# The experts' TensorE program cut into pages of 254 instruction slots that end in hinted branches

## The chip, the cores and the metric

The kernel runs on one core of a Trainium2 chip. The metric is the device time in microseconds of one execution. [...] The program of the experts' stage is fully unrolled, so its TensorE stream is more than a hundred thousand instructions long.

## What is computed

The reference is one inference step of a small trunk layer: 1024 latent and 128 prompt tokens of width 1024 go through adaptive normalisation, one input projection, an RWKV mixer and a neighbourhood attention side by side, an output projection, and then sixteen experts, each of which picks its own tokens. The change touches the experts alone, whose core is this:

```python
def expert_choice_ffn(h, router, e_gate, e_up, e_down):
    b, t, _ = h.shape
    cap = EC_FACTOR * t // N_EXPERTS
    aff = jax.nn.softmax(jnp.einsum('btd,de->bte', h, router).astype(jnp.float32), axis=-1)
    gate, idx = lax.top_k(jnp.swapaxes(aff, 1, 2), cap)
    bidx = jnp.arange(b)[:, None, None]
    xe = h[bidx, idx]
    hid = jax.nn.silu(jnp.einsum('becd,edf->becf', xe, e_gate)) * jnp.einsum('becd,edf->becf', xe, e_up)
    ye = jnp.einsum('becf,efd->becd', hid, e_down) * gate[..., None].astype(h.dtype)
    return jnp.zeros_like(h).at[bidx, idx].add(ye)
```

An expert takes 128 latent and 16 prompt tokens, so 144 columns (TOK); its three weight matrices are 1024 by 2816 and are all in fp32.

## The kernel before

The stages head, rwkv, attention, output, topk and experts follow one another with a barrier between them. The experts' stage begins near 1480 us and lasts to the end.

In `experts` (from line 2250) the inner width of 2816 is walked in steps of 256 columns: 11 steps for an expert (ND), 176 steps in all (N), counted by n. For each step SyncE loads 1 MB of gate weights, 1 MB of up weights (into the tile e_wgu, four buffers) and 1 MB of down weights (e_wd, six buffers), at lines 2359 to 2363. Each load waits until TensorE has released the buffer.

TensorE's program is written in the order in which it is to run. The gate and up products use a seven-product scheme over half blocks: `product(n, g, q)` for q from 0 to 6 and g for gate and up, each 8 calls of `matmul` with 72 moving columns (line 2508). Two calls in a row use the two halves of 64 output rows. A call in fp32 becomes two weight loads and two matmul instructions, so four instruction slots. The down products of step n, 16 units of two calls with 144 columns (`down`, line 2533), are dealt out between the products of the steps two later by the due times of `due`, so that one unit follows each 8 product calls. `turned` (line 2449) transposes a 128 by 128 block by a matmul with the identity; `token`, `prompt_token`, `output` and `prompt_output` use it and are put at q of 3 by `between`. `wait_ge` calls stand in front of the products (lines 2587 to 2594) and in front of the first down unit of a step (lines 2526 and 2527).

VectorE forms the sums of weight blocks that the scheme wants, mixes the products and multiplies the hidden values; ScalarE does the copy of the first product and the sigmoid; GpSimd gathers and scatters tokens by indirect DMA. None of this is touched.

No branch stands in TensorE's program of the stage before the change: the instructions lie one behind the other in memory from the stage's begin to its end.

Of the kernel before, what the change touches and what calls it, by code (L numbers as in the profile page):

```python
# [106 lines left out]
class Link:  # L107
# [17 lines left out]
    def leave(self, times):  # L125
        assert self.count == self.per, (self.sem, self.count)
        self.base, self.count = self.start + times * self.per, 0

def rows_view(ap, n, row=0):  # L130
# [2119 lines left out]
def experts(K, A):  # L2250
# [6 lines left out]
    nc = K.nc  # L2257
# [4 lines left out]
    WG, WD = 4, 6  # L2262
# [16 lines left out]
    with ctx:  # L2279
# [24 lines left out]
        g_in = [sem(f"gate_up_in{i}") for i in range(WG)]  # L2304
        d_in = [sem(f"down_in{i}") for i in range(WD)]
# [3 lines left out]
        ts_ok, ws_ok, wsum_ok = sem("token_chain"), sem("weight_chain"), sem("weight_sums")  # L2309
# [38 lines left out]
        with nc.Block() as block:  # L2348
# [92 lines left out]

            @block.tensor
            def _(pe):
                def turned(b, out, src, n=P):

                    for c in CS:
                        if c.start < n:
                            c = slice(c.start, min(c.stop, n))
                            last = nc.tensor.matmul(bank[b][c, out], src[:, c], K.ident[:, :], start=True, stop=True)  # L2449
                    return last  # L2450

                def token(e, h):

                    if h == 0:
                        pe.wait_ge(x_in, 16 * e + 16)
                        if e >= 2:
                            pe.wait_ge(s_ok, 2 * e - 2)
                        if e == GROUP[0][1]:
                            pe.wait_ge(xp_ok, 4)
                        for g, (first_e, last_e) in enumerate(GROUP):  # L2460
                            if e == last_e + 1:
                                pe.wait_ge(sp_ok, 2 * g + 2)
                    elif e:
                        pe.wait_ge(xa_ok, e + 1)
                    for k in range(HALF):
                        at = h * HALF + k
                        last = turned(3 if e or h == 0 else 2, slice(k * P, (k + 1) * P), xe[:, at * P:(at + 1) * P])
                    last.then_inc(x_ps if h else xh_ps, 1)

                def prompt_token(g, h):  # L2470

                    if h == 0:
                        pe.wait_ge(xp_in, 16 * g + 16)
                        if g:
                            pe.wait_ge(s_ok, 2 * GROUP[0][1] - 2)
                    elif g:
                        pe.wait_ge(xp_ok, 2 * g + 1)
                    for k in range(HALF):
                        at = h * HALF + k
                        last = turned(3 if g else h, slice(k * P, (k + 1) * P), xp[:, at * P:(at + 1) * P])  # L2480
                    last.then_inc(xp_ps, 1)

                def prompt_output(g, h):

                    if h == 0:
                        pe.wait_ge(yc_ok, GROUP[g][1])
                        pe.wait_ge(xp_ok, 2 * len(GROUP))
                        pe.wait_ge(s_ok, 2 * GROUP[g][1])
                    else:
                        pe.wait_ge(sp_ok, 2 * g + 1)  # L2490
                    n = (GROUP[g][1] - GROUP[g][0]) * CAPP
                    for k in range(HALF):
                        last = turned(3, slice(k * P, (k + 1) * P), ypT[:, h * HALF + k, :], n)
                    last.then_inc(yp_ps, 1)

                def product(n, g, q):

                    s = n % WG
                    x, xs, ws, w = xT[n // ND % 2], xsum[n // ND % 2], wsum[n % 2], wgu[s][:, g, :, :]
                    k1, k2, f1, f2 = slice(0, HALF), slice(HALF, KD), slice(0, P), slice(P, 2 * P)  # L2500
                    t1, t2 = slice(0, HT), slice(HT, TOK)
                    a = (w[:, k1, f1], w[:, k2, f1], ws[:, 1, g, :, :], w[:, k1, f2], ws[:, 0, g, :, :],
                         ws[:, 2, g, :, :], w[:, k2, f2])[q]
                    b = (x[:, k1, t1], x[:, k2, t1], xs[:, 1, :, :], xs[:, 0, :, :], xs[:, 3, :, :], x[:, k2, t2],
                         xs[:, 2, :, :])[q]
                    for k in range(HALF):
                        for c in CS:
                            last = nc.tensor.matmul(bank[4 + 2 * (n % 2) + g][c, q * HT:(q + 1) * HT], a[:, k, c], b[:, k, :],  # L2508
                                                    start=(k == 0), stop=(k == HALF - 1))
                    return last  # L2510

                def up(n, i):

                    f, k = divmod(i, KD)
                    for h, c in enumerate(CS):
                        last = nc.tensor.matmul(bank[5 + 2 * (n % 2)][c, f * TOK:(f + 1) * TOK],
                                                wgu[n % WG][:, 1, k, f * P + h * CH:f * P + (h + 1) * CH],
                                                xT[n // ND % 2][:, k, :], start=(k == 0), stop=(k == KD - 1))
                    return last

                def down(i):
                    n, r = divmod(i, UNITS)
                    e, j = divmod(n, ND)
                    b, k = divmod(r, KD)
                    if r == 0:
                        pe.wait_ge(d_in[n % WD], 16 * (n // WD + 1))
                        pe.wait_ge(hid_ok, n + 1)
                        if j == 0 and e:
                            pe.wait_ge(ya_ok, e)
                            pe.wait_ge(yv_ok, e)  # L2530
                    at = (k % PER_BANK) * TOK
                    for h, c in enumerate(CS):
                        last = nc.tensor.matmul(bank[k // PER_BANK][c, at:at + TOK],  # L2533
                                                wd[n % WD][:, b, k * P + h * CH:k * P + (h + 1) * CH],
                                                hid[n % 2][:, b, :], start=(j == 0 and b == 0 and k % PER_BANK == 0),
                                                stop=(j == ND - 1 and b == DUO - 1), skip_group_check=True)
                    if r == UNITS - 1:
                        last.then_inc(used, 1)
# [8 lines left out]
                def output(e, h):  # L2547

                    if h == 0:
                        pe.wait_ge(ya_ok, e + 1)  # L2550
                        pe.wait_ge(yv_ok, e + 1)
                        if e < LASTE:
                            pe.wait_ge(xv_ok, e + 2)
                    elif e < LASTE:
                        pe.wait_ge(s_ok, 2 * e + 1)
                    for k in range(HALF):
                        last = turned(3 + (h if e == LASTE else 0), slice(k * P, (k + 1) * P), yT[:, h * HALF + k, 0:CAP])
                    last.then_inc(y_ps, 1)

                def output_last_prompt(k):  # L2560

                    last = nc.tensor.transpose(bank[5 + k // HALF][0:CAPP, (k % HALF) * P:(k % HALF + 1) * P],
                                               yT[:, k, CAP:TOK], K.ident[:, :])
                    if k % HALF == HALF - 1:
                        last.then_inc(yp_ps, 1)
# [18 lines left out]
                for n in range(N):  # L2584
                    e, j = divmod(n, ND)
                    if j == 0:
                        pe.wait_ge(xa_ok, e + 1)
                        pe.wait_ge(xs_ok, e + 1)
                    pe.wait_ge(g_in[n % WG], 32 * (n // WG + 1))
                    if n >= 2:  # L2590
                        pe.wait_ge(hid_ok, n - 1)
                    for q in range(QS):
                        if q == 2:
                            pe.wait_ge(wsum_ok, n + 1)
                        last = product(n, 0, q)
                        if mats(n) == 2:
                            done = downs(done, STEPS * n + 2 * q)
# [9 lines left out]
                done = downs(done, due(N * UNITS))  # L2607
                for h in range(2):
                    output(NE - 1, h)
                pe.wait_ge(sp_ok, 4)  # L2610
                for k in range(KD):
                    output_last_prompt(k)
                pe.wait_ge(pick_ok, 3)
                for h in range(2):
                    pe.wait_ge(sp_ok, 2 * len(GROUP) + h + 1)
                    nc.tensor.matmul(bank[h][:, :], pick[:, :], yp[0:CAPP, h * 512:(h + 1) * 512],
                                     start=True, stop=True).then_inc(pick_ps, 1)

# [350 lines left out]
```

## Time and profile before

| what | value |
|---|---|
| runs before the change, three | 3656.52, 3657.77, 3664.26 us |
| median | 3657.77 us |
| the profiled execution: its own time | 3664.57 us |
| the profiled execution: span of its instructions | 3662.8 us |
| mean granted TensorE clock | 0.98 |
| instructions in the profile | 154096 |
| TensorE, matmuls | busy 3345.7 us, 91% |
| VectorE | busy 2133.3 us, 58% |
| ScalarE | busy 764.4 us, 21% |
| GpSimd | busy 384.6 us, 10% |
| DMA traffic | 670.98 MB, 183 GB/s over the span |

The span is what the profile's rows add up to; the execution's own time is 1.8 us longer, for what lies around it. "PE" is TensorE's matmul side and "PEld" its weight loads, which run beside the matmuls.
### The profile page before, as it was taken

What the parts mean: (1) busy time and instruction counts of PE and PEld (TensorE: products, weight loads), DVE (VectorE), ACT (ScalarE), POOL (GpSimd) and SP (SyncE); (2) the same over time, 40 slices, a digit from 0 to 9 for tenths busy, and PEclk for the clock granted to TensorE, in tenths of its full rate; (3) what the DMA queues carried; (4) which work ended last, traced back from release to release, by engine and by line L of the source; (5) the groups of instructions that cost most, each with busy time, mean ns of one, the idle gap of its engine ahead of it and who ended that gap; (6) DMA issues with size and microseconds to landing.
All of it is one profiled execution on the core that took longest, in us unless ns stands there. A gap on an engine that the chain in (4) does not pass through costs nothing.

```text
span 3662.8 us, 154096 instructions
## 1 busy us (share of the span) xinstructions
PE 3345.7 (91%) x72354; PEld 2883.5 (79%) x72354; DVE 2133.3 (58%) x3890; ACT 764.4 (21%) x1815; POOL 384.6 (10%) x536
## 2 busy tenths in 40 slices
PE   7989898998999986699999999999999999999998
PEld 3575767666555543599999999999999999999997
DVE  3567566665344445556566566565656565665655
ACT  3434344443344432000000000000000000000002
POOL 0142415243211000000000000000001000000001
PEclk9999999999999987799999999999999999999999
DMA  8200000000311131878778777777778777877775
GB/s 348 70 5 9 18 9 17 10 14 4 101 32 26 42 110 58 304 258 282 264 276 276 267 280 264 275 271 267 267 268 281 263 270 271 284 269 266 270 269 191
DMA packets 500361, 670.98 MB, mean 183 GB/s; under 512 B 31598, under 2 KB 438406, under 8 KB 496654
## 3 DMA queue, kind: packets, MB, share of 16 engines
q1 hardware_dynamic: 494030, 641.74, 49.8%
q0 software_dynamic: 5520, 19.34, 2.5%
q8 instruction: 568, 9.31, 1.0%
q14 instruction: 67, 0.55, 0.0%
q10 hardware_dynamic: 176, 0.05, 0.0%
HBM read 631.68 MB, written 28.30 MB: 180 GB/s over the span
## 4 chain that ended last, share of the span: by engine, by line
PE 56%; issue 3%; DVE 0%; DMA 0%; ACT 0%; DVEq 0%; POOLq 0%
PE banks L2508 34%; PE banks L2533 20%; PE banks L2449 2%; DMA e_xe<-scratch_h2d,idx 0%; DVE e_wgu L2812 0%; DVE e_wgu L2881 0%; DVE e_xe L2870 0%; DVE e_wsum L2720 0%; DVE e_wsum L2725 0%; DVE e_wgu L2715 0%; ACT e_xp L2648 0%; ACT e_xT L2648 0%; DVE e_wsum L2710 0%; DVE e_ye L2783 0%; DVE e_xpT L2729 0%
## 5 line engine op out<-in xcount | busy, mean ns | idle before, releaser
L2533 PE MATMUL banks<-e_hid,e_wd 128*64 128x144 f32 x11264 | 1273.1, 287 | 21.2 <-issue 18.1
L2533 PEld LDWEIGHTS banks<-e_hid,e_wd 128*64 128x64 f32 x11264 | 768.5, 137 | 32.9 <-issue 32.5
L2508 PE MATMUL banks<-e_xsum,e_wgu 128*64 128x72 f32 x11264 | 524.6, 227 | 32.2 <-issue 31.7
L2508 PE MATMUL banks<-e_xsum,e_wsum 128*64 128x72 f32 x11264 | 525.9, 227 | 25.9 <-issue 23.8
L2508 PEld LDWEIGHTS banks<-e_xsum,e_wgu 128*64 128x64 f32 x11264 | 499.4, 138 | 36.4 <-issue 35.8
L2508 PEld LDWEIGHTS banks<-e_xsum,e_wsum 128*64 128x64 f32 x11264 | 501.3, 137 | 31.3 <-issue 29.0
L2508 PE MATMUL banks<-e_xT,e_wgu 128*64 128x72 f32 x11264 | 515.5, 227 | 10.7 <-issue 10.5
L2743 DVE TENSOR_TENSOR e_gu<-e_first,banks 128x288 f32<-128x288 f32 x176 | 80.0, 455 | 762.3 <-ACT e_first L2629 565.3
L2508 PEld LDWEIGHTS banks<-e_xT,e_wgu 128*64 128x64 f32 x11264 | 496.6, 137 | 13.6 <-issue 13.6
L2629 ACT ACTIVATE e_first<-banks 128x144 f32<-128x144 f32 x176 | 51.1, 290 | 1518.7 <-PE banks L2508 1518.7
L2508 PE MATMUL banks<-e_xT,e_wsum 128*64 128x72 f32 x5632 | 263.0, 227 | 22.7 <-issue 22.3
L2508 PEld LDWEIGHTS banks<-e_xT,e_wsum 128*64 128x64 f32 x5632 | 247.4, 137 | 28.5 <-issue 28.4
L2725 DVE TENSOR_TENSOR e_wsum<-e_wgu,e_wsum 128x1024 f32<-128x1024 f32 x176 | 215.5, 1224 | 5.5
L2710 DVE TENSOR_TENSOR e_wsum<-e_wgu 128x1024 f32<-128x1024 f32 x176 | 214.5, 1219 | 3.2 <-DMA e_wgu<-in_e_up 3.2
L2720 DVE TENSOR_TENSOR e_wsum<-e_wgu 128x1024 f32<-128x1024 f32 x176 | 214.5, 1219 | 0.1
L2715 DVE TENSOR_TENSOR e_wgu<-e_wgu 128x1024 f32<-128x1024 f32 x176 | 214.4, 1218 | 0.1
L606 PE MATMUL banks<-hT_x,wblk 128*128 128x512 f32 (+1 forms) x624 | 212.7, 496 | 0.0
L606 PEld LDWEIGHTS banks<-hT_x,wblk 128*128 128x128 f32 x624 | 102.6, 192 | 100.3 <-issue 98.7
L1398 DVE TENSOR_TENSOR r_TW<-r_TW,banks 128x256 f32<-128x256 f32 (+1 forms) x360 | 129.4, 392 | 81.0 <-PE banks L830 76.9
L1377 DVE TENSOR_TENSOR r_X<-banks,level 128x128 f32<-128x128 f32 x360 | 98.0, 289 | 100.4 <-PE banks L809 96.4
L2431 POOL DMA_INDIRECT scratch_ffn<-e_ye,idx x15 | 23.8, 1583 | 1262.2 <-DVE e_ye L2783 1262.2
L809 PE MATMUL banks<-r_TW,r_M 64*64 64x64 f32 x2880 | 122.9, 229 | 27.0 <-ACT r_TW L1069 18.0
(401 smaller groups left out, 4750.1 us busy)
## 6 DMA issues: line engine op xcount, KB each, us to landing
e_wgu<-in_e_gate SPq DMA_DIRECT2D x176, 1024.0 KB, 5.4
e_wgu<-in_e_up SPq DMA_DIRECT2D x176, 1024.0 KB, 8.7
e_wd<-in_e_down SPq DMA_DIRECT2D x176, 1024.0 KB
h_wmod<-in_w_mod SPq DMA_DIRECT2D x24, 1024.0 KB, 15.3
wblk<-in_w_in SPq DMA_DIRECT2D x22, 512.0 KB, 21.7
h_x<-in_x_sample SPq DMA_DIRECT2D x8, 512.0 KB, 6.9
wo<-in_w_out SPq DMA_DIRECT2D x2, 2048.0 KB, 12.0
scratch_ffn<-hT_x SPq DMA_DIRECT2D x8, 512.0 KB, 5.1
```

What stands on the lines that cost most here:

```text
L606: last = nc.tensor.matmul(bank[first + c][:, 0:n], wblk[buf][:, kc, :], K.hT[:, kc, at:at + n], start=(kc == 0), stop=(kc == KD - 1))
L809: last = nc.tensor.matmul(bank[4 + d][HS[h], i * CH:(i + 1) * CH], M[g % 3][f, d, i, 0, 0:CH], TW[g % 2][f, d, 0, i, :], start=True, stop= ...
L1377: V.tensor_tensor(X[:, d, :, :], bank[4 + d][:, 0:P].rearrange("p (i t) -> p i t", t=CH), K.level[:, d, lev, :].unsqueeze(1).broadcast_to( ...
L1398: V.tensor_tensor(tw, tw, both, ALU.add).then_inc(tw_ok, 1)
L2449: last = nc.tensor.matmul(bank[b][c, out], src[:, c], K.ident[:, :], start=True, stop=True)
L2508: last = nc.tensor.matmul(bank[4 + 2 * (n % 2) + g][c, q * HT:(q + 1) * HT], a[:, k, c], b[:, k, :], start=(k == 0), stop=(k == HALF - 1))
L2533: last = nc.tensor.matmul(bank[k // PER_BANK][c, at:at + TOK], wd[n % WD][:, b, k * P + h * CH:k * P + (h + 1) * CH], hid[n % 2][:, b, :], ...
L2710: V.tensor_tensor(weight_sum(n, 0), a11, a21, ALU.subtract).then_inc(ws_ok, 1)
L2715: V.tensor_tensor(a21, a21, a22, ALU.add).then_inc(ws_ok, 1)
L2720: V.tensor_tensor(weight_sum(n, 1), a21, a11, ALU.subtract).then_inc(ws_ok, 1)
L2725: V.tensor_tensor(weight_sum(n, 2), a12, weight_sum(n, 1), ALU.subtract).then_inc(wsum_ok, 1)
L2743: V.tensor_tensor(gu[:, 0:m, 0:4:3, :], first[:, 0:m, :].unsqueeze(2).broadcast_to([P, m, 2, HT]), blocks(1, 2), ALU.add).then_inc(mix_ok, 1)
```

## The change

A class `Pages` counts the instruction slots that the experts' TensorE program uses. At the start it asks for an address at a multiple of 256 slots and branches there. [...] Branch and hint are the two slots that 254 leaves of 256. A matmul call is counted as four slots and a wait as one. The target of each branch is the block that comes next in the program's order. Nothing else is changed: the matmuls, their order, the waits, the other engines and all DMAs are as before.

```diff
+class Pages:
+    SLOTS = 254
+
+    def __init__(self, nc, eng, name):
+        self.nc, self.eng, self.name, self.pages, self.used = nc, eng, name, 0, 0
+        eng.addr_align(256, offset=0, max_nops=0)
+        eng.br(name + "0")
+        nc.switch_bb(name + "0")
+        self.hint = eng.mark_branch_hint_location()
+
+    def take(self, slots):
+
+        if self.used + slots > self.SLOTS:
+            self.pages, self.used = self.pages + 1, 0
+            self.eng.br(self.name + str(self.pages)).branch_hint(self.hint)
+            self.nc.switch_bb(self.name + str(self.pages))
+            self.hint = self.eng.mark_branch_hint_location()
+        self.used += slots
...
             def _(pe):
+                pages = Pages(nc, pe, "e_page")
+
+                def wait(sem, value):
+                    pages.take(1)
+                    pe.wait_ge(sem, value)
+
                 def turned(b, out, src, n=P):
 
                     for c in CS:
                         if c.start < n:
                             c = slice(c.start, min(c.stop, n))
+                            pages.take(4)
                             last = nc.tensor.matmul(bank[b][c, out], src[:, c], K.ident[:, :], start=True, stop=True)
...
                     for k in range(HALF):
+                        pages.take(8)
                         for c in CS:
                             last = nc.tensor.matmul(bank[4 + 2 * (n % 2) + g][c, q * HT:(q + 1) * HT], a[:, k, c], b[:, k, :],
                                                     start=(k == 0), stop=(k == HALF - 1))
...
                     if r == 0:
-                        pe.wait_ge(d_in[n % WD], 16 * (n // WD + 1))
-                        pe.wait_ge(hid_ok, n + 1)
+                        wait(d_in[n % WD], 16 * (n // WD + 1))
+                        wait(hid_ok, n + 1)
...
                     at = (k % PER_BANK) * TOK
+                    pages.take(8)
                     for h, c in enumerate(CS):
```

All other `pe.wait_ge` calls of the stage become `wait` in the same way, the transposes of the last prompt rows take four slots each, and so do the two matmuls that pick them.

## Rows read from the trace of the kernel before

**Rows 1.** The page's head and its first part, busy time by engine.
```profile
span 3662.8 us, 154096 instructions
PE 3345.7 (91%) x72354; PEld 2883.5 (79%) x72354; DVE 2133.3 (58%) x3890; ACT 764.4 (21%) x1815; POOL 384.6 (10%) x536
```

**Rows 2.** The page's chain of waits: share of the span by engine.
```profile
PE 56%; issue 3%; DVE 0%; DMA 0%; ACT 0%; DVEq 0%; POOLq 0%
```

**Rows 3.** The page's DMA queues: packets, MB, share.
```profile
q8 instruction: 568, 9.31, 1.0%
```

**Rows 4.** Windows: length, PE, PEld, DVE, ACT, POOL busy, PEclk, DMA share, GB/s.
```profile
1600.00:2000.00 400.00, 382.28 (x9788) 376.74 (x9785) 245.74 (x366) 28.98 (x76) 7.78 (x6) 1.00 0.79 273
...
3200.00:3600.00 400.00, 376.78 (x9604) 371.60 (x9602) 239.51 (x355) 27.48 (x73) 13.21 (x10) 1.00 0.78 268
```

**Rows 5.** Waits, whole experts' stage (1475 to 3663 us): total us, times, longest.
```profile
PE banks L2508 <- issue: 88.3, 106, 3.7
...
PE banks L2533 <- issue: 18.1, 28, 1.9
...
PE banks L2449 <- issue: 3.2, 3, 1.2
```

**Rows 6.** Waits of PE, 1600 to 3600 us.
```profile
PE banks L2508 <- issue: 76.0, 98, 2.6
PE banks L2533 <- issue: 16.6, 26, 1.9
```

**Rows 7.** Timeline of PE, 2480 to 2500 us: start, us, group [idle before].
```profile
2480.88 0.41 PE L2533 MATMUL banks<-e_hid,e_wd 128*64 128x144 f32 x2
2482.15 0.58 PE L2533 MATMUL banks<-e_hid,e_wd 128*64 128x144 f32 x5 [0.87 <-issue]
...
2488.16 0.66 PE L2508 MATMUL banks<-e_xT,e_wsum 128*64 128x72 f32 x14 [0.46 <-issue]
```

**Rows 8.** DMA queues, 2482.2 to 2485.8 us, the one row that there is.
```profile
q1 hardware_dynamic: 1298, 1.42, 109.8%
```

**Rows 9.** DMA queues, 2485.8 to 2486.0 us.
```profile
q8 instruction: 1, 0.02, 27.6%
```

**Rows 10.** DMA queues, 2488.2 to 2489.2 us, the one row that there is.
```profile
q1 hardware_dynamic: 27, 0.09, 23.1%
```

**Rows 11.** DMA queues, 2489.2 to 2490.3 us.
```profile
q8 instruction: 1, 0.02, 5.7%
```

**Rows 12.** DMA queues, 1620 to 3600 us.
```profile
q8 instruction: 377, 6.18, 1.2%
```

**Rows 13.** Timeline of PE, 2507.4 to 2509.7 us, three groups on end.
```profile
2507.45 0.72 PE L2508 MATMUL banks<-e_xsum,e_wsum 128*64 128x72 f32 x16
2507.95 0.47 PE L2533 MATMUL banks<-e_hid,e_wd 128*64 128x144 f32 x4
2508.19 0.72 PE L2508 MATMUL banks<-e_xsum,e_wgu 128*64 128x72 f32 x16
```

**Rows 14.** DMA queues, 800 to 860 us, in the rwkv stage.
```profile
DMA packets 18, 0.28 MB, mean 5 GB/s; under 512 B 0, under 2 KB 0, under 8 KB 0
...
q8 instruction: 16, 0.26, 2.0%
```

**Rows 15.** Line 2527, 2476 to 2477 us: the wait ahead of a down unit.
```profile
L2527 PEldq EVENT_SEMAPHORE  x1: 51/51/51, 2476.4 to 2476.4; - x1
```

**Rows 16.** Timeline of PE, 2475.9 to 2477 us: that down unit's matmuls.
```profile
2476.91 0.29 PE L2533 MATMUL banks<-e_hid,e_wd 128*64 128x144 f32 x2
```

**Rows 17.** Lines 544 and 2190: branches and semaphore instructions by engine, duration ns.
```profile
L544 SPq EVENT_SEMAPHORE  x1: 17/17/17, 918.7 to 918.7; - x1
...
L544 PEldq EVENT_SEMAPHORE  x1: 51/51/51, 918.7 to 918.7; - x1
...
L2190 POOLq COMPARE_BRANCH  x1: 33/33/33, 1440.0 to 1440.0; - x1
...
L2190 DVEq COMPARE_BRANCH  x1: 53/53/53, 1479.8 to 1479.8; - x1
```

More of the change, by code:

```diff
@@ L2454, in token @@
                     if h == 0:
-                        pe.wait_ge(x_in, 16 * e + 16)
+                        wait(x_in, 16 * e + 16)
                         if e >= 2:
-                            pe.wait_ge(s_ok, 2 * e - 2)
+                            wait(s_ok, 2 * e - 2)
                         if e == GROUP[0][1]:
-                            pe.wait_ge(xp_ok, 4)
+                            wait(xp_ok, 4)
                         for g, (first_e, last_e) in enumerate(GROUP):
                             if e == last_e + 1:
-                                pe.wait_ge(sp_ok, 2 * g + 2)
+                                wait(sp_ok, 2 * g + 2)
                     elif e:
-                        pe.wait_ge(xa_ok, e + 1)
+                        wait(xa_ok, e + 1)
                     for k in range(HALF):
@@ L2472, in prompt_token @@
                     if h == 0:
-                        pe.wait_ge(xp_in, 16 * g + 16)
+                        wait(xp_in, 16 * g + 16)
                         if g:
-                            pe.wait_ge(s_ok, 2 * GROUP[0][1] - 2)
+                            wait(s_ok, 2 * GROUP[0][1] - 2)
                     elif g:
-                        pe.wait_ge(xp_ok, 2 * g + 1)
+                        wait(xp_ok, 2 * g + 1)
                     for k in range(HALF):
@@ L2485, in prompt_output @@
                     if h == 0:
-                        pe.wait_ge(yc_ok, GROUP[g][1])
-                        pe.wait_ge(xp_ok, 2 * len(GROUP))
-                        pe.wait_ge(s_ok, 2 * GROUP[g][1])
+                        wait(yc_ok, GROUP[g][1])
+                        wait(xp_ok, 2 * len(GROUP))
+                        wait(s_ok, 2 * GROUP[g][1])
                     else:
-                        pe.wait_ge(sp_ok, 2 * g + 1)
+                        wait(sp_ok, 2 * g + 1)
                     n = (GROUP[g][1] - GROUP[g][0]) * CAPP
@@ L2525, in down @@
                     if r == 0:
-                        pe.wait_ge(d_in[n % WD], 16 * (n // WD + 1))
-                        pe.wait_ge(hid_ok, n + 1)
+                        wait(d_in[n % WD], 16 * (n // WD + 1))
+                        wait(hid_ok, n + 1)
                         if j == 0 and e:
-                            pe.wait_ge(ya_ok, e)
-                            pe.wait_ge(yv_ok, e)
+                            wait(ya_ok, e)
+                            wait(yv_ok, e)
                     at = (k % PER_BANK) * TOK
+                    pages.take(8)
                     for h, c in enumerate(CS):
@@ L2549, in output @@
                     if h == 0:
-                        pe.wait_ge(ya_ok, e + 1)
-                        pe.wait_ge(yv_ok, e + 1)
+                        wait(ya_ok, e + 1)
+                        wait(yv_ok, e + 1)
                         if e < LASTE:
-                            pe.wait_ge(xv_ok, e + 2)
+                            wait(xv_ok, e + 2)
                     elif e < LASTE:
-                        pe.wait_ge(s_ok, 2 * e + 1)
+                        wait(s_ok, 2 * e + 1)
                     for k in range(HALF):
@@ L2560, in output_last_prompt @@
                 def output_last_prompt(k):
+                    pages.take(4)
                     last = nc.tensor.transpose(bank[5 + k // HALF][0:CAPP, (k % HALF) * P:(k % HALF + 1) * P],
@@ L2586, in _ @@
                     if j == 0:
-                        pe.wait_ge(xa_ok, e + 1)
-                        pe.wait_ge(xs_ok, e + 1)
-                    pe.wait_ge(g_in[n % WG], 32 * (n // WG + 1))
+                        wait(xa_ok, e + 1)
+                        wait(xs_ok, e + 1)
+                    wait(g_in[n % WG], 32 * (n // WG + 1))
                     if n >= 2:
-                        pe.wait_ge(hid_ok, n - 1)
+                        wait(hid_ok, n - 1)
                     for q in range(QS):
                         if q == 2:
-                            pe.wait_ge(wsum_ok, n + 1)
+                            wait(wsum_ok, n + 1)
                         last = product(n, 0, q)
@@ L2609, in _ @@
                     output(NE - 1, h)
-                pe.wait_ge(sp_ok, 4)
+                wait(sp_ok, 4)
                 for k in range(KD):
                     output_last_prompt(k)
-                pe.wait_ge(pick_ok, 3)
+                wait(pick_ok, 3)
                 for h in range(2):
-                    pe.wait_ge(sp_ok, 2 * len(GROUP) + h + 1)
+                    wait(sp_ok, 2 * len(GROUP) + h + 1)
+                    pages.take(4)
                     nc.tensor.matmul(bank[h][:, :], pick[:, :], yp[0:CAPP, h * 512:(h + 1) * 512],
```

## The prediction

> **What bounds the kernel now.** I read the head of the page first: TensorE's matmuls are busy for 91% of the span, VectorE for 58% [rows 1]. Then the windows of the experts' stage: in 400 us PE is busy for 377 to 382 us at a granted clock of 1.00, and the DMA engines for 0.78 to 0.79 [rows 4]. So TensorE bounds the stage, and some 20 us in 400 are lost on it. The chain of waits has 3% "issue" [rows 2]: not a wait for an engine or a load. The waits give the size: 88.3, 18.1 and 3.2 us, 109.6 us of idle matmul time in 137 pieces over the whole stage [rows 5]; between 1600 and 3600 us it is 92.6 us in 124 pieces in its two large rows [rows 6]. A piece is 0.80 us on average.
>
> What is missing in these pieces is the instructions themselves. Queue q8 brought 568 packets [rows 3]; the two TensorE rows count 144,708 instructions [rows 1], with a few hundred waits, which over 256 is 568. So the stream comes in packets of 256 instructions, one for each, and none is brought twice. In the busy stretch there are 377 packets in 1980 us [rows 12], one each 5.25 us. The cadence without a stall is read from the timeline: 16 product and 4 down matmuls from 2507.45 to 2508.19 us, 0.74 us for 40 slots with their weight loads, 18.6 ns a slot [rows 13]. 256 slots are 4.8 us at that.
>
> When is a packet fetched? At 2482.15 us PE resumes after an idle piece and so has just crossed a border [rows 7]. Until 2485.8 us only weight data moves, on all engines' time [rows 8]; then one packet of q8 starts [rows 9]; and at 2488.16 us PE resumes from the next idle piece [rows 7], 2.4 us behind the packet's start. The third time the DMA engines are all but quiet (0.23 busy), and the packet starts between 2489.2 and 2490.3 us, 1.0 us or little more behind the crossing [rows 10, 11]. So the fetch of the next page is asked for when the sequencer enters the present one; it starts 1.0 us later on quiet DMA engines and 3.7 us later behind a burst of weights, and is usable 2.4 us after that. Entering to usable takes 3.4 to 6.1 us, against 4.8 us for a page's work. The late ones are the idle pieces. In the rwkv stage, with 5 GB/s of DMA, 16 packets come in 60 us, one each 3.75 us [rows 14], near the 3.4 us floor.
>
> The sequencer runs ahead of PE: the wait in front of a down unit is at 2476.4 us, its matmuls at 2476.91 us [rows 15, 16]. That lead of some 0.45 us hides what the sequencer alone does, except behind an idle piece, where the queue is empty.
>
> **The change part by part.** The sum stands against the profiled execution, 3664.6 us with a span of 3662.8; the median of the runs is 3657.8, so I move the result down by 7.
>
> Slots and pages. A step has 112 product calls and 32 down calls, 576 slots; 176 steps are 101,376. Transposes and prompt rows are 586 calls, 2,344 slots; the waits are 1,065. That is 104,785 slots, 409 pages before. By the order of the code a page closes with 247 to 254 slots used, 250.4 on average: 419 pages. With hint and branch a page is 249 to 256 slots, up to seven short of a border; I take it that blocks are laid on the borders as the change says. A page on time costs only its slots, so nothing here. A late page ends by the fetch's clock, not its own work, and now carries 5.6 slots less: 5.6 x 18.6 ns = 0.10 us for each of 137 late pages, 14 us. Of ten more pages a third are late with 0.8 us each, 3 us. Pages that were just on time become late by as little, 3 us.
>
> Hint and branch. No row has a branch or a hint on TensorE. Below stand the compare-and-branch rows, 33 ns on POOL and 53 ns on DVE; a semaphore instruction is 51 ns on PE and 17 ns on SP [rows 17], so PE's sequencer may want up to three times as long: my estimate is 0.13 us for the branch and 0.05 us for the hint. On the 282 pages on time this lies within the lead of 0.45 us (cover gone: 0.18 us each, 51 us). On the late ones the branch waits for the page and comes after it, with an empty queue: 137 x 0.18 = 25 us. The ends: 0.05 us for both (7 us), since some instruction must run, and for the upper end all the lead used up, 0.45 us (62 us). I take 0.18 as nearest to the rows.
>
> [...]
>
> Time of the fetch. The hint is the first instruction of a page, and the fetch of the next page is already asked for on entering a page: 1.0 us to the packet's start on quiet engines is what the queue itself seems to want. [...] What makes packets late is the weights' burst on the DMA engines, and that is unchanged. I take a gain of nothing. Ends: all idle pieces gone, 109.6 us, with up to 0.15 us more for each piece as a matmul's modelled end overlaps it, so 130 us; on the other side a second packet or a fetch begun only at the branch (below).
>
> [...]
>
> One DMA queue, SyncE's and POOL's programs and all waits stay as they are; buffers are released as late as TensorE is, and VectorE at 58% has room. Sum: 14 + 3 + 3 + 25 = 45 us, so 3664.6 + 45 - 7 = 3703 us.
>
> **The rivals.** *Main case, mild loss,* chance 0.48: own range from 3675 (branch at 0.05 us) to 3765 us (0.45 us for each late page, with 20 us more for pages that this makes late).
>
> *The hint gets the page earlier,* 0.22. [...]
>
> *Nothing happens,* 0.15. Each branch leads to the block behind it; a back end may drop it, and then hint and page are empty; or the terms cancel: 3651 to 3665 us.
>
> *The branch costs a fetch,* 0.15: slower on another scale. Either hint and own prefetch bring the same block twice: a packet is busy 5.7% of 16 engines in 1.1 us, 1.0 us [rows 11], so each of 137 late pages, and up to all 419, is 1.0 us later, 3800 to 4080 us. Or entering by a branch finds nothing fetched ahead: 419 times 3.4 us less the lead of 0.45 us, less the 130 us lost now, is 1,100 us, so 4,760 us. For it: no row shows a prefetch behind a taken branch. Against: the target is the next block, which is being fetched anyway. [...]
>
> [...]
>
> **How the numbers follow.** The likeliest case gives 3703 us. About 0.2% (7 us) is what a measurement of this kernel tells from no change. Faster takes 0.22, same 0.15, slower the mild and the costly case, 0.63. For eight in ten the range takes in the mild case, no change and most of the faster one, and ends where the double packet begins to cost: 3540 to 3790 us. What is left out is the branch that fetches, and the last of the gain.
>
> **What would show it.** In the changed profile q8 should have some ten packets more, 578; about 820 to 980 would be double fetches. Idle "issue" time of PE should grow from 109.6 us to about 150 us in 140 to 170 pieces; near nothing would be the faster rival. The packet's start behind an idle piece should stay at 1.0 to 3.7 us. The cadence of 0.74 us for 40 slots should stay on pages on time; a gap of 0.1 to 0.2 us at every border would say that the lead doesn't cover the branch. If instructions and packets are as before, the change did nothing. I am wrong if PE's idle time falls, or if a packet starts earlier than 1.0 us behind its border.

## The result, and the profile after

The changed kernel takes 3711.48 us (median of four runs, 3707.28 to 3714.12) against 3657.14 us before: 1.0144 times as long, with a 95% interval of 1.0127 to 1.0162. That is 54 us more; the forecast was 3703 us, and its likeliest case is what happened. The profiled execution took 3707.28 us, its span is 3705.6 us.

The head of the page, its q8 row and its chain, as in [rows 1 to 3]:

```profile
span 3705.6 us, 154933 instructions
...
PE 3337.3 (90%) x72354; PEld 2874.5 (78%) x72354; DVE 2132.6 (58%) x3890; ACT 765.3 (21%) x1815; POOL 388.9 (10%) x536
...
q8 instruction: 581, 9.52, 1.0%
...
PE 55%; issue 4%; DVE 0%; DMA 0%; ACT 0%; DVEq 0%; POOLq 0%
```

There are 837 instructions more in the trace: 419 branches and 418 hints. The instruction queue brought 581 packets, 13 more than in [rows 3]. No page was fetched twice. "Issue" in the chain is 4% of the span, 3% before. Laid end to end, the 419 pages with their branches and hints (251 slots on average) would fill 411 packets, some four more than before; with 13 more, each page has become a packet of its own: one packet starts between the ends of any two branches that follow each other, 417 times in 417. The granted clock is 1.00 in the busy stretch, as in [rows 4]; the window from 2000 to 2400 us:

```profile
2000.00:2400.00 400.00, 371.36 (x9500) 364.70 (x9497) 236.78 (x353) 28.56 (x75) 6.72 (x5) 1.00 0.76 263
```

The waits of PE over the whole experts' stage, to be held against [rows 5]:

```profile
PE banks L2538 <- issue: 126.4, 149, 3.4
...
PE banks L2565 <- issue: 34.4, 38, 1.7
...
PE banks L2478 <- issue: 3.7, 6, 0.7
```

Idle time for want of instructions is 164.5 us in 193 pieces, where it was 109.6 us in 137. The difference is 55 us. The two profiled executions are only 42.8 us apart in span, because the stage's first product matmul stands at 1498.51 us before and at 1492.97 us after; from there to the end it is 48 us. The idle time covers that, and as a measure of the loss it is some 7 us too large: PE's busy time at the head of the page is 8 us less than in [rows 1]. None of PE's waits for a load or an engine grew by more than 0.5 us.

The branches at the pages' ends (L146) and the hints at the begin of the pages behind them (L148), in the whole stage (min/median/max in ns):

```profile
L146 PEldq COMPARE_BRANCH  x418: 302/477/2477, 1494.3 to 3688.4; - x140
...
L148 PEldq BRANCH_PREFETCH_HINT  x417: 31/36/36, 1494.7 to 3675.5; - x139
```

The minimum, 0.30 us, I take for the branch itself, and what is above it for waiting for the page: the 175 branches between 1620 and 3500 us that last over 0.6 us end 2.36 us behind their page's packet's start at the median, nine in ten between 2.33 and 2.40 us. By that, over half of the branches come before their page does: the median is 0.48 us, and 64% of those between 1620 and 3500 us last over 0.32 us.

One late page, first in the timeline of PE (start, us, group, idle before), then the branch and the hint in it:

```profile
2456.53 0.43 PE L2538 MATMUL banks<-e_xsum,e_wgu 128*64 128x72 f32 x8
2457.66 0.46 PE L2538 MATMUL banks<-e_xsum,e_wgu 128*64 128x72 f32 x7 [0.69 <-issue]
```

```profile
L146 PEldq COMPARE_BRANCH  x1: 1441/1441/1441, 2456.1 to 2456.1; - x1
```

```profile
L148 PEldq BRANCH_PREFETCH_HINT  x1: 36/36/36, 2457.6 to 2457.6; - x1
```

The sequencer reaches the branch at 2456.1 us and is held there for 1.44 us. PE works on until 2456.96 us, stands idle for 0.69 us, and resumes at 2457.66 us, behind branch and hint. The q8 packets around it, by windows of the DMA queues: one between 2455.1 and 2455.2 us, none between 2455.2 and 2458.2 us, and the next between 2458.2 and 2458.3 us:

```profile
q8 instruction: 1, 0.02, 58.9%
```

```profile
q1 hardware_dynamic: 181, 0.68, 56.3%
```

```profile
q8 instruction: 1, 0.02, 63.2%
```

From the packet's start to PE's resuming it is 2.5 us here. Over the pages between 1620 and 3500 us that lost more than 0.3 us, the median is 2.52 us, and it was 2.34 us in the kernel before. That difference of 0.18 us is what branch and hint add to a late page. The next packet again starts only after the page is entered: here 0.7 us behind the branch's end, and over the pages between 1620 and 3500 us never less than 0.65 us behind it. The sections below take up when.

Two things can be counted in the traces. In the kernel before, 121 of the 122 gaps over 0.35 us between PE's starts (1620 to 3500 us) lie at the same place, or one slot beside it, when the slots are counted modulo 256: the idle pieces do sit on the packets' borders. And in the changed kernel PE takes exactly 16 more weight loads with their matmuls between the branch's start and the gap, in 157 of 166 late pages. So TensorE's sequencer is 16 matmuls ahead; at 0.037 us each [rows 13] that is a lead of 0.6 us by this estimate.

### The profile page after: what moved, and what is told of

It reads as the page before. It is cut to its first block, busy times and chain, and to the rows that moved or that the text cites. A ratio compares the mean times of both kernels' runs of the same rounds, so it can differ in the third digit from the quotient of the medians.

```text
span 3705.6 us, 154933 instructions
## 1 busy us (share of the span) xinstructions
PE 3337.3 (90%) x72354; PEld 2874.5 (78%) x72354; DVE 2132.6 (58%) x3890; ACT 765.3 (21%) x1815; POOL 388.9 (10%) x536
## 4 chain that ended last, share of the span: by engine, by line
PE 55%; issue 4%; DVE 0%; DMA 0%; ACT 0%; DVEq 0%; POOLq 0%
PE banks L2538 34%; PE banks L2565 19%; PE banks L2478 2%; DMA e_xe<-scratch_h2d,idx 0%; DVE e_wgu L2846 0%; DVE e_wgu L2915 0%; DVE e_xe L2904 0%; DVE e_wsum L2754 0%; DVE e_wsum L2759 0%; DVE e_wgu L2749 0%; ACT e_xp L2682 0%; ACT e_xT L2682 0%; DVE e_wsum L2744 0%; DVE e_ye L2817 0%; DVE e_xpT L2763 0%
## 5 line engine op out<-in xcount | busy, mean ns | idle before, releaser
L2565 PE MATMUL banks<-e_hid,e_wd 128*64 128x144 f32 x11264 | 1119.9, 287 | 36.8 <-issue 34.4
L2565 PEld LDWEIGHTS banks<-e_hid,e_wd 128*64 128x64 f32 x11264 | 621.6, 137 | 43.7 <-issue 43.5
L2538 PE MATMUL banks<-e_xsum,e_wsum 128*64 128x72 f32 x11264 | 488.0, 227 | 47.8 <-issue 45.9
L2538 PE MATMUL banks<-e_xsum,e_wgu 128*64 128x72 f32 x11264 | 484.4, 227 | 37.5 <-issue 37.4
L2538 PEld LDWEIGHTS banks<-e_xsum,e_wsum 128*64 128x64 f32 x11264 | 459.8, 137 | 56.0 <-issue 53.9
L2538 PEld LDWEIGHTS banks<-e_xsum,e_wgu 128*64 128x64 f32 x11264 | 456.5, 137 | 46.6 <-issue 46.5
L2538 PE MATMUL banks<-e_xT,e_wgu 128*64 128x72 f32 x11264 | 479.0, 226 | 8.8 <-issue 8.8
L2538 PEld LDWEIGHTS banks<-e_xT,e_wgu 128*64 128x64 f32 x11264 | 456.5, 137 | 10.1 <-issue 9.8
L2538 PE MATMUL banks<-e_xT,e_wsum 128*64 128x72 f32 x5632 | 244.3, 227 | 34.4 <-issue 34.4
L2538 PEld LDWEIGHTS banks<-e_xT,e_wsum 128*64 128x64 f32 x5632 | 227.8, 137 | 41.4 <-issue 41.4
```

## The experiments

**The weights' bursts taken away, before and after.** Weights are loaded for the first steps alone:

```diff
-                    if n >= WG:
-                        sp.wait_ge(gu_ps, n - WG + 1)
-                    sp.dma_start(wgu[n % WG][:, 0, :, :], gv[:, e, :, f]).then_inc(g_in[n % WG], 16)
-                    sp.dma_start(wgu[n % WG][:, 1, :, :], uv[:, e, :, f]).then_inc(g_in[n % WG], 16)
-                    if n >= WD:
-                        sp.wait_ge(used, n - WD + 1)
-                    sp.dma_start(wd[n % WD][:, :, :], dv[:, e, j * DUO:(j + 1) * DUO, :]).then_inc(d_in[n % WD], 16)
+                    if n < WG:
+                        sp.dma_start(wgu[n % WG][:, 0, :, :], gv[:, e, :, f]).then_inc(g_in[n % WG], 16)
+                        sp.dma_start(wgu[n % WG][:, 1, :, :], uv[:, e, :, f]).then_inc(g_in[n % WG], 16)
+                    if n < WD:
+                        sp.dma_start(wd[n % WD][:, :, :], dv[:, e, j * DUO:(j + 1) * DUO, :]).then_inc(d_in[n % WD], 16)
```

with the waits for the loads at constants, so that both programs still run every matmul; what they compute is not the layer's output.

> The kernel before, with the experts' weights loaded for the first four (down: six) of 176 steps alone; the later steps compute with what lies in the buffers, so the experts' output is not the layer's. With the weights' bursts gone, theory A (late pages are late because their packet starts behind the burst): packets start 1.0 to 1.5 us behind the border, no page is late in the steady stretch, issue idle of PE falls from 95.8 us to under 10 us between 1600 and the end, and the time falls by 110 to 130 us: 3525 to 3550 us. The rival (the lateness is the fetcher's own, bursts or not): idle stays above 60 us, 3600 us or more.

> The same edit on the changed kernel: weights loaded for the first steps alone, the experts' output is not the layer's. Theory A (the change costs through late pages only: fewer slots on each, and a branch behind an empty queue): as fast as the quiet kernel before within 10 us. The rival (each page costs 0.13 us by its branch, hint and padding, late or not): 50 us or more slower than the quiet kernel before.

The kernel before became 3514.46 us (0.961 of it, 0.959 to 0.963), the changed one 3521.89 us (0.9634, 0.9613 to 0.9655). All waits of PE for instructions between 1600 and 3500 us, first of the quiet kernel before, then of the quiet changed one:

```profile
PE banks L2531 <- issue: 0.5, 2, 0.3
```

```profile
PE banks L2536 <- issue: 3.5, 4, 1.2
...
PE banks L2563 <- issue: 0.6, 2, 0.3
```

In 400 us PE is now busy for all 400, at 19.1 ns a slot (two slots for a matmul and its weight load), near the 18.6 ns of [rows 13]; the window from 2000 to 2400 us of the quiet kernel before:

```profile
2000.00:2400.00 400.00, 400.00 (x10485) 400.00 (x10483) 260.80 (x389) 31.59 (x83) 7.70 (x6) 1.00 0.05 11
```

So pages are late with the weights' traffic and next to none without it: in the kernel before, 121 pages between 1620 and 3500 us lost over 0.3 us, and 3 in the quiet one. Taking the traffic away was worth 144 us in the kernel before. The changed kernel has 419 branches, hints and padded pages here too, each branch at 0.31 us:

```profile
L146 PEldq COMPARE_BRANCH  x418: 297/306/2621, 1505.1 to 3503.7; - x140
```

and they cost 7 us together by the medians and 9 us by the ratios, whose intervals overlap, in place of 54. That fits a lead of 0.6 us, which hides a branch of 0.31 us and a hint of 0.04 us. The loss of the change goes through the late pages.

**Pages of 246 slots.** `SLOTS = 246` in place of 254.

> Pages of at most 246 slots: 433 pages in place of 419, still one branch and one hint in each. If a page costs a full fetch period whatever it holds: 14 x 5.24 us more, 3785 us. By the terms of the prediction (175 late pages with 8 slots less, 0.15 us each, and half of 14 pages at 0.85 us): 32 us more, 3743 us. If only branch and hint cost, 2 us more, 3713 us.

3742.55 us, 1.026 (1.0236 to 1.0283), so 42 us above the changed kernel as ratios to the kernel before. The prediction's terms said 32 us, a full fetch period for each page 73 us. Fourteen pages cost 3.0 us each, with 11 us of uncertainty on the 42: the terms' 32 us are just within it, a full period for each page is not. The packets fit that: they came each 5.12 us here between 1620 and 3500 us, and 5.22 us in the changed kernel. Shorter pages on time do follow each other sooner.

**Two branches in each block.** `SLOTS = 126`.

> Parts of at most 126 slots: 864 branches and 864 hints, two of each in a block of 256, and 432 blocks, as many as with pages of 246 slots. So against that kernel only a branch and a hint in the middle of each block are added. Theory A (branch and hint of 0.35 us lie within the sequencer's lead of 0.45 us, except soon after a late page): 0 to 40 us above the pages of 246 slots. The rival (each branch costs TensorE 0.13 us or more, lead or not): 56 us or more above them, and with 0.31 us in full 134 us above.

3745.04 us, 1.0262 (1.0236 to 1.0288), against 1.026 with one branch: 431 branches and 431 hints more cost nothing that can be seen, with an uncertainty of 13 us. Those that stay in their block are shorter:

```profile
L146 PEldq COMPARE_BRANCH  x863: 187/203/3123, 1497.1 to 3723.5; - x173
```

**Pages filled to 251 slots at least.** `take(4)` before each call in place of `take(8)` before each pair.

> A page may now be closed between the two calls of a pair, so it is filled to 251 to 254 slots: 415 pages in place of 419, and all else as in the change. If each page costs a full fetch period of 5.24 us whatever it holds (the profile after: as many packets in 1980 us as before, though pages are shorter), four pages less give 20 us back: 3690 us. By the terms of the prediction (late pages only, 0.8 us a page and 0.04 us for each late page) it is 10 us: 3701 us. If only the branches cost (0.13 us for each), under 1 us: 3711 us.

3695.46 us, 1.0136 (1.0113 to 1.0158), 3 us below the changed kernel as ratios, with an uncertainty of some 10 us (the four runs spread from 3686 to 3703 us). There are 577 packets, four fewer. It speaks against the 20 us of a full period for each page; it can't tell 10 us from nothing.

**The pages without the hint.**

```diff
-            self.eng.br(self.name + str(self.pages)).branch_hint(self.hint)
+            self.eng.br(self.name + str(self.pages))
...
-            self.hint = self.eng.mark_branch_hint_location()
```

> The pages and branches of the change, without the hint. Theory A (the fetch of the next page is asked for on entering a page, by the fetcher itself; the hint only repeats it): 3690 to 3712 us, q8 again 581 packets, branches on time 0.31 us, late ones as long as in the changed kernel. Theory B (the hint is what fetches behind a branch): each of 419 branches pays a fetch of 3 us or more that nothing overlaps, over 4700 us. Theory C (the hint disturbs the fetcher and makes packets late): under 3685 us, with the packets starting nearer to the branch's end.

3664.07 us, 1.0044 (1.0028 to 1.006), lower than all that theory A gave. By its time it would fit theory C, but the trace shows another reason: of the 418 branches between pages 18 are left.

```profile
L145 PEldq COMPARE_BRANCH  x18: 168/170/318, 1785.6 to 3365.5; - x18
```

The other 400 branches to the next block did not reach the chip, and 569 packets are those of an unpaged program. Why 18 stayed, the run doesn't tell. This kernel is nearly the one before with its begin on a border, and tells nothing of hints.

**Branches without hints, in another way.** No branch is written at a page's end; the next page is only asked for at a multiple of 256 slots, and the hint at the first page's begin goes too:

```diff
-            self.eng.br(self.name + str(self.pages)).branch_hint(self.hint)
-            self.nc.switch_bb(self.name + str(self.pages))
-            self.hint = self.eng.mark_branch_hint_location()
+            self.eng.addr_align(256, offset=0, max_nops=0)
```

> [...] Theory A (the fetcher itself asks for the next block on entering one, the hint is idle): the same as the change, 1.011 to 1.016. If the hint is what fetches behind a branch, each page pays 3 us: over 1.2. If the hint delays the fetch, clearly under 1.010. Should the profile show no branches at all, this says nothing of them and equals the pages with empty instructions.

3699.12 us, 1.0111 (1.0089 to 1.0133). In the trace a branch stands at the end of each page all the same, 419 of them with the one into the first page, and no hint; the packets are again 581. The row has 18 empty instructions as well, which the run doesn't explain:

```profile
L145 PEldq COMPARE_BRANCH  x418: 292/576/3373, 1510.5 to 3681.3; - x140
L145 PEldq NOP  x18: 13/13/13, 1799.9 to 3398.3; - x18
```

The pages are fetched as well as with the hint: one packet starts between the ends of two branches, 417 times in 417, and between 1620 and 3500 us it starts 0.66 us behind a branch's end at the earliest, where the changed kernel has 0.65 us. Between a packet's start and PE's resuming it is 2.40 us, where the change has 2.52 and the kernel before 2.34. So of the 0.18 us on a late page the branch has 0.06, as it ends 2.34 us behind the packet's start at the median (those over 0.6 us), when PE resumes in the kernel before, and the hint 0.12. The hint brings nothing that can be seen; by the two ratios it costs 12 us, with an uncertainty of 10 us, as their intervals just overlap.

**The hint one page earlier.** Each hint names the branch of the next page:

```diff
-            self.eng.br(self.name + str(self.pages)).branch_hint(self.hint)
+            branch = self.eng.br(self.name + str(self.pages))
+            if self.ahead:
+                branch.branch_hint(self.ahead)
+            self.ahead = self.hint
```

> Each hint stands one page earlier: the first instruction of a page names the branch at the end of the next page, two pages ahead of its use; the next page itself is left to the fetcher. If a third page can be held, every packet is asked for some 4.7 us earlier, idle falls to near nothing, and the time to 3540 to 3580 us. If there is room for two only (each page is fetched while one runs), the hint either is ignored (3711 us, 581 packets) or drives out the next page, which then is fetched again: some 1000 packets and over 4500 us. I think ignored or dropped is likeliest.

3715.04 us, 1.0156 (1.0128 to 1.0184), and 581 packets: the changed kernel again. The first branch between pages has no hint here, and it is the one that the trace lacks (417 in place of 418). A hint two pages ahead fetched nothing earlier and nothing twice.

**Pages padded with empty instructions.** The same edit with `max_nops=16` in place of 0.

> Pages filled exactly as in the change, but the rest of each block of 256 is filled with empty instructions, so no branch and no hint: 419 pages of the same content that run over their borders in sequence. Theory A in two terms (shorter late pages, and a branch behind an empty queue). From the pages of 246 slots, 14 more pages with their branches cost 42 us, 3.0 us each; ten more pages than before are 30 us, and the branches carry the other 24: this kernel at +20 to +35 us over the kernel before (ratio 1.006 to 1.010). If all is the page count, +54 us (1.0144); if all is the branch, within 5 us of before.

3800.11 us, 1.0391 (1.0364 to 1.0417), 143 us more: none of the three values. The control failed as a control, since an empty instruction is not free. Its record is 13 ns, but they follow each other 0.071 us apart at the median of the stage; seven of them in one page go from 2053.3 to 2053.7 us:

```profile
L145 PEldq NOP  x7: 13/13/13, 2053.3 to 2053.7; - x7
```

With 7.1 in a page on average, that is 0.5 us, most of the lead. The reading that fits, argued and not isolated by a run, is that with the lead used up the sequencer enters a page later against PE, and asks for the next one later. On pages on time, the earliest packets (5th percentile) start 1.06 us behind PE's border, and 0.37 us in the changed kernel; 55% of the pages are late, and 47% there. Since this kernel can't stand for short pages without a branch, no run here separates the shorter pages' share of the 54 us from the branches' share.

**The borders elsewhere.** The kernel before with `pe.addr_align(256, offset=128, max_nops=0)` ahead of the stage's program.

> The kernel before, with the begin of the experts' TensorE program put on slot 128 of a block: the same instructions, with all borders elsewhere. The variant without hints, whose branches the compiler dropped, had its begin on slot 0 and was 1.0044. If the place of the borders moves the time by itself, this one is off by as much either way (0.995 to 1.006), and that much of the change's 1.0144 could be placement. If it is within 0.15% of before, placement is not a term.

3657.56 us, 1.0007 (0.999 to 1.0024). The unpaged kernel above, which has its borders elsewhere too, is at 1.0044. So the place of the borders may be worth between nothing and 0.4%, and up to 16 us of the change's 54 could be placement. The experiments don't settle how much is.

**Weights in paced pieces, no pages.** The kernel before with its loads cut up, and each piece released by TensorE's progress (the waits for the loads count the larger number of pieces):

```diff
+                    for i in range(6):
+                        if n >= WG:
+                            if i == 0:
+                                sp.wait_ge(gu_ps, n - WG + 1)
+                            else:
+                                sp.wait_ge(paced, 6 * (n - WG + 1) + i)
+                        if i < 4:
+                            g, k = divmod(i, 2)
+                            k = slice(k * HALF, (k + 1) * HALF)
+                            sp.dma_start(wgu[n % WG][:, g, k, :], (gv, uv)[g][:, e, k, f]).then_inc(g_in[n % WG], 16)
+                        else:
+                            if i == 4 and n >= WD:
+                                sp.wait_ge(used, n - WD + 1)
+                            sp.dma_start(wd[n % WD][:, i - 4, :], dv[:, e, j * DUO + i - 4, :]).then_inc(d_in[n % WD], 16)
...
                         if q == QS - 1:
                             last.then_inc(gu_ps, 1)
+                        else:
+                            last.then_inc(paced, 1)
```

> No pages; the kernel before with its weights loaded in six pieces of 512 KB for each step, each released by TensorE's progress through the step (one piece for each of six of its seven products) in place of three of 1 MB in a burst. Theory A (a packet of instructions starts late because it stands behind the burst in the DMA engines): the start falls from up to 3.7 us to under 2 us behind the border, late pages become few, 3560 to 3610 us. If the delay does not hang on the backlog (an engine is as slow for a packet in a paced stream), it stays at 3650 to 3665 us. If pacing starves TensorE or VectorE of weights, slower, with waits for e_wgu in the profile.

3602.54 us, 0.9836 (0.9801 to 0.987).

The second has twelve pieces of 256 KB, and `product(n, 0, q)` counts up `paced` as well:

> The paced kernel with twelve pieces of 256 KB a step in place of six of 512 KB, released by 12 of its 14 half products. If the packet's delay follows the backlog, smaller pieces leave less of it: late pages fall further, 0.972 to 0.982 of the kernel before (3560 to 3595 us). If the delay is that of a packet among others at the same mean rate, it stays at the 0.984 of six pieces. The down rows are cut to 2 KB, which may cost DMA rate; waits for e_wd would show that.

3554.24 us, 0.9718 (0.9693 to 0.9743): 103 us faster than the kernel before by the ratio, and faster than both kernels. The waits for instructions of the whole stage, with twelve pieces, against [rows 5]:

```profile
PE banks L2518 <- issue: 34.2, 37, 3.4
...
PE banks L2543 <- issue: 3.0, 5, 0.9
```

37.2 us in 42 pieces, where it was 109.6 in 137. The weights' bytes are the same. The windows row of 2000 to 2400 us has PE busy for 396.5 us, and the DMA engines busier than before, at 0.90 against 0.79 in [rows 4]:

```profile
2000.00:2400.00 400.00, 396.50 (x10323) 395.30 (x10323) 257.84 (x383) 30.05 (x79) 7.71 (x6) 1.00 0.90 288
```

So it is not the mean load of the DMA engines that makes pages late. What changed is when a packet starts: it was over 2.5 us behind PE's border for 51% of the pages between 1620 and 3500 us before, and for 14% here (medians 2.5 and 1.6 us; 0.1 us in the quiet kernel). That less weight data stands ahead of the packet is the reading that fits; no view shows the engines' backlog itself. VectorE waits for up weights 13.0 us once and 7.4 us in three pieces, against 3.2 us before, and PE's wait for e_wsum behind it stays at 1.9 us; no wait for e_wd shows. A share of 0.90 moves 288 GB/s here, and 0.79 moved 273 before, so the engines move less for the time that they are busy; whether by the shorter rows or the smaller pieces, the run doesn't say. Smaller pieces and pacing came together in both kernels, so the runs don't say what each is worth.

## Why the prediction was right

**Slots and pages.** 419 pages, as counted, and 419 branches with the one into the first page. Thirteen packets more, where some ten were said. The slots were counted a little high: branch and hint taken off, a page in the trace has 249.0 slots on average and not 250.4, in part since PE's stream has 861 waits in the whole kernel where 1,065 were counted for the stage alone. A page is 7.0 slots shorter than a full one, so the term for a late page is 0.13 us and not 0.10. The idle time grew by 55 us and not by 40, and stands in 193 pieces, where 140 to 170 were said: too low, on the same side as the sum.

**Late pages.** The time that PE's starts lose at borders (gaps over 0.16 us, less the normal step of 0.06) was 0.326 us a page before and is 0.460 us after, with 44% and 47% of the pages late, between 1620 and 3500 us. On 409 and 419 pages these are 133 and 193 us, 60 us more. The terms of the prediction rebuilt with that share are 197 late pages: at 0.18 us for branch and hint 35 us, at 0.13 us for the shorter page 26 us, and with the forecast's two small terms of 3 us each 67 us. The forecast had 25, 14, 3 and 3. The rebuilt sum is above the 48 to 54 us of the stage and the medians, so the mechanism (late pages get longer) is borne out and the sum is not, and that 45 came near 54 is partly luck. What the rebuilt sum has too much no run explains; a gain that was put at nothing (below, under the time of the fetch) is one candidate, and placement, worth up to 16 us either way, another. What was mis-sized for certain is the number of late pages in the branch term: 137 is the number of idle pieces that the profile names, and a gap shorter than a matmul's modelled length is not among them.

**Branch and hint.** The 0.18 us on a late page was right as a sum and wrong in its parts. Estimated were 0.13 us for the branch and 0.05 us for the hint, both in the open. A branch to the next block takes 0.30 us and a hint 0.036 us; but the branch lies for the most part under the page's own arrival, and 0.06 us of it shows, while hint and what lies around it show with 0.12. On pages on time the lead covers both, as the quiet pair shows (7 us for 419 pages, not clear of noise); the step at a border on time is 0.05 us in the changed kernel and 0.06 us before, where 0.1 to 0.2 us was to be the sign of a lead that doesn't cover the branch. The lead itself is 0.6 us by the count above, and was put at 0.45. The shortest branch on TensorE is 0.17 us, in the kernel where 18 branches were left.

**Time of the fetch.** The step put the hint's gain at nothing. The hint one page earlier (3715.04 us) and the branches without hints (3699.12 us), with 581 packets each, bear it out. One thing named in the prediction as a sign of error did occur: packets start less than 1.0 us behind a border. In the quiet kernel before they start 0.1 us behind PE's border at the median, and in the quiet changed kernel 0.3 us; in the kernel before the earliest on pages on time (5th percentile) are at 0.1 us too, so the sign could not tell a hint from none. The sequencer enters the page ahead of PE, so 1.0 us holds only behind an idle piece; there the earliest (5th percentile) are 1.08 us behind PE's resuming before, and 0.53 us after. So the packet starts 0.2 us later on pages on time, and 0.5 us earlier against PE's resuming on late ones. Against the late page's own packet it is some 0.4 us earlier: 2.34 + 1.08 us before, 2.52 + 0.53 us after, and 2.40 + 0.62 us without the hint, so it comes with the branch and not with the hint. Why a branch should do that stays open. The term of nothing was not quite nothing in either case, but the two are small beside the 1.0 to 3.7 us that [rows 7 to 11] have between a crossing and the next packet.

**The rivals.** The earlier page did not come. The range's lower end of 3540 us has the idle pieces gone by an earlier page, a term that no run with a hint shows: the idle time grew by 55 us, and q8 has 581 packets with the hint, without it and with the hint a page earlier. The dropped branch is real, but only without a hint: 400 of 418 were dropped then, none with it. The main case's own range was written down wrongly: by its terms it begins at 3685 us (3657.6 with 14, 3, 3 and 7) and ends near 3760, not at 3675 and 3765; the measured 3711 us is within either. The branch that costs a fetch is excluded by 581 packets, and by the unhinted branches at 1.0111: the next block is fetched behind a taken branch with no hint at all. A border costs nearly nothing on quiet DMA engines (0.5 us of idle time in 1900 in the quiet kernel before), and not so under the weights' traffic, whose removal gave 144 us.

## What to carry to other kernels

Idle time called "issue" at regular distances on an engine with a long unrolled program may be its instruction fetch, as it was here (121 of 122 gaps on a border). To find out, compare the packets of its instruction queue with its instructions, see whether the idle pieces lie at one place modulo the packet's length, and see what other traffic is on the DMA engines when a packet should start. The cure that worked is in the traffic and not in the program's layout: bulk loads cut in pieces and paced by the consumer's progress gave 2.8% here, with the DMA engines busier and not idler. What is put into the stream for the sequencer alone was nearly free only where pages came on time: branch and hint, 0.34 us a page, cost 7 us on 419 pages in the quiet pair and 54 us where 47% of the pages were late, and empty instructions of 0.5 us a page cost 143 us.

## What the runs showed of the hardware

- TensorE resumes on a late page 2.34 us behind its packet's start at the median (nine in ten between 2.19 and 2.45 us), and 2.31 us with the traffic taken away, at the median of the only three pages that lost over 0.3 us there; what moves with the traffic is the packet's start, 2.5 us behind PE's border at the median with it and 0.1 us without.
- TensorE's sequencer ran 16 matmuls ahead of the engine, 0.6 us in this stream: counted at 157 of 166 late pages.
- A taken branch on TensorE takes 0.30 us into the next block and 0.17 to 0.19 us at the shortest otherwise; a hint's record is 0.031 us at the shortest and 0.036 us at the median.
- The next block is fetched behind a taken branch without a hint, and a hint two pages ahead made no difference that can be seen: 581 packets in all three forms, 3699.12 us without hints and 3715.04 us with the early ones, where the change has 3711.48.
- Empty instructions on TensorE have a record of 13 ns each and follow each other 0.071 us apart in the sequencer.
- 143 us for 0.5 us of empty instructions in each page, where 0.34 us of branch and hint cost 54 on pages of the same content: the price rises steeply between the two.
